# A hybrid attention layer on eight cores: the meta buffer zeroed ahead of one value difference, and part of two heads' keys loaded six tiles earlier

## The chip, the cores and the metric

The kernel runs on the 8 cores of one Trainium2 chip. Every core runs the same program on its own queries; no core waits for another. The metric is the time in microseconds of the slowest core. TensorE is the matmul engine (PE, its weight loads PEld), VectorE is DVE, ScalarE is ACT, GpSimd is POOL, and SyncE (SP, its DMA queue SPq) issues nearly all DMAs.

## What is computed

One layer of a streaming encoder over 2064 positions (16 meta tokens and 2048 frames) of width 1024: a norm, one input projection, three groups of heads (A: the top 256 keys of an indexer, softmax; B: a sliding window; C: stick-breaking), gates, an output projection. The change lies where group C begins. Its mixer, cut to the core:

```python
def stick_breaking_mixer(q, k, v, pos):
    def block(args):
        qb, qpos = args
        z = jnp.einsum('bqhd,bshd->bhqs', qb, k).astype(jnp.float32) * D_HEAD ** -0.5
        causal = (pos[None, :] < qpos[:, None])[None, None]
        sp = jnp.where(causal, jax.nn.softplus(z), 0.0)
        tail = lax.cumsum(sp, axis=3, reverse=True)
        a = jnp.exp(jnp.where(causal, z - tail, -jnp.inf))
        return jnp.einsum('bhqs,bshd->bqhd', a.astype(v.dtype), v)
```

The kernel doesn't form the weights a. It takes sigmoid(-z), forms running products of them from the last key down (the remainders), and multiplies these by differences of neighbouring values, v[s-1] - v[s]. That gives the same sum; the last value is added at the end.

## The kernel before

Positions stand in 17 key tiles: tile 0 is the 16 meta tokens, tile k holds columns 16 + 128(k-1) onward (`key_tile`), so tile 9 begins at column 1040. Each core has two groups of 128 queries, group 1 over all 2064 keys, group 0 over 1040.

**Stages.** The first (`project_tokens`) projects the core's own tokens. The second (`keys_and_choice`) makes the keys of group C (20 products, five for each pair of heads) and its values (17 products, one for each tile), and beside it the indexer's scores and the choice of keys for group A. The third (`stick_breaking`) is group C's mixer, and the last two are the softmax mixers and the output projection. Every matmul of the projections is done in three passes of high and low parts.

**The values' round trip.** Once a value product is made, ScalarE takes it to SBUF (`high_part`), SyncE stores it to `scr["v_c"]` (`store`, L1035), and after the store has landed loads the same rows again, one row earlier, into a ring of four places (`previous_values`, L970 to L975). GpSimd then subtracts (`difference`, L981). The reload for tile k is issued after the store of tile k+1 has been issued, and it waits for the store of tile k to land.

**The seam.** The second stage leaves the products of its last two tiles, 15 and 16 (`LATE = 2`), to the third. There TensorE does them in four parts each, between the score units of steps 0 and 1 (`plan`, "late"). Stage three goes through 16 steps, for each pair of heads group 1 then group 0: steps 0 and 1 are heads 0 and 1 in group 1, 2 and 3 the same heads in group 0, 4 and 5 heads 2 and 3 in group 1, and so on. A step has score units (`fill`, L1561, three in group 1 and two in group 0), ScalarE's sigmoid (`take`, L1624), VectorE's two scans (L1671, L1674), and two steps later the transposes (L1574), the copies to SBUF (`copy_bank`, L1638) and, after an odd step, the products with the value differences (`values`, L1587). These products go by groups of four tiles, and each waits for the difference of its highest tile: the last full group waits for difference 16. The meta tile comes last in each step, and its copy goes to a buffer of its own, `pT_meta`, in which only 16 rows are written; the rest must be zero. Two banks serve all transposes, so a copy that is late stops TensorE's next transposes.

**GpSimd's order.** In the second stage it does differences 0 to 14. In the third it waits for all products, zeroes `pT_meta` (L1532), does the late differences 15 and 16, then multiplies gates. ScalarE's first two meta copies wait for `pT_zeroed`.

**SyncE's order.** Loads for the third stage are placed by hand after the store of a given tile (`load_early`). After tile 8: the first query pairs of both groups. After tile 9: the keys of head 0. Tile 10: the choice of group 1 is stored. Tile 12: the choice of group 0 is stored, head 1's keys and the last 344 columns of head 2 (to `early_in["tail"]`) are loaded. Tile 13: three query pairs. Tile 14: the keys of heads 2 and 3 from column 0 to `TAIL_FROM` (1720), and two query pairs. A head's keys are two loads (`load_stick_keys`, L1404), a high and a low part of 64 rows each. They go into slots 2 and 3 of `h_hi`, the array that also holds the tokens which the value products read; the product of tile k reads that tile's columns of all slots. In the third stage SyncE does the stores of tiles 15 and 16, the reloads 14, 15 and 16, the last 344 columns of head 3, one query pair, the last values, the gates and the keys of heads 4 to 7, and then the loads of the next stage, most of which wait for TensorE's steps (L1526).

TensorE's `fill` waits for all loads of a head, 16 on the semaphore for each.

Of the kernel before, what the change touches and what calls it, by code (L numbers as in the profile page):

```python
# [35 lines left out]
TILES = XT + 1  # L36
# [23 lines left out]
def group_keys(g):  # L60

    return N_META + HALF * (g + 1)


def key_tile(t):

    return (0, N_META) if t == 0 else (N_META + P * (t - 1), P)
# [720 lines left out]
def score_units(g):  # L788

    n = group_keys(g)  # L790
    parts = -(-n // (2 * BANK))
    return [(n // parts * i, n // parts * (i + 1)) for i in range(parts)]


def halves(c0, c1):

    middle = (c0 + c1) // 2
    return [(0, c0, middle), (1, middle, c1)]
# [22 lines left out]
LATE = 2  # L821

SPLIT_HEADS = (2, 3)
TAIL_HEAD = 2
TAIL_FROM = halves(*score_units(1)[-1])[1][1]


def keys_and_choice(nc, ctx, ps, key_weights, last_latents, t, h_hi, h_lo, plain, ki, qi, wi, w_raw, scr, c_stored, places, first_keys, early_in):
# [158 lines left out]
    def load_early(sp, k):  # L987

        if k == 7:
            sp.wait_ge(w_lo_done, len(tiles))  # L990
            sp.dma_start(early_in["hidden"], t["stick_hidden"]).then_inc(early_in["hidden_in"], 16)
        elif k == 8:
            sp.wait_ge(pe_unit, len(units))
            for g in (1, 0):
                load_query_pair(sp, scr["q_c"][g], early_in["queries"][g][0], 0, early_in["q_in"][g][0])
        elif k == 9:
            wait_keys_stored(sp)
            sp.wait_ge(row_read, 1)
            load_stick_keys(sp, scr, 0, first_keys, early_in["kc_in"][0])
        elif k == 10:  # L1000
            store_choice(sp, 1)
        elif k == 12:
            sp.wait_ge(sel_st, 16)
            store_choice(sp, 0)
            load_stick_keys(sp, scr, 1, ki, early_in["kc_in"][1])
            for part in range(2):
                sp.dma_start(early_in["tail"][DH * part:DH * part + DH, :].bitcast(F32),
                             scr["k_c"][part, TAIL_HEAD, :, TAIL_FROM:]).then_inc(early_in["kc_in"][TAIL_HEAD], 16)
        elif k == 13:
            sp.wait_ge(sel_st, 16 * GROUPS)  # L1010
            for m in range(1, HEADS // 2):
                load_query_pair(sp, scr["q_c"][1], early_in["queries"][1][m], m, early_in["q_in"][1][m])
        elif k == 14:
            for h in SPLIT_HEADS:
                load_stick_keys(sp, scr, h, h_hi[:, h, :], early_in["kc_in"][h], 0, TAIL_FROM)
            for m in (1, 2):
                load_query_pair(sp, scr["q_c"][0], early_in["queries"][0][m], m, early_in["q_in"][0][m])

# [85 lines left out]
    @block.gpsimd  # L1104
    def _(pool):

        for n in range(1, len(tiles) - 1):
            pool.wait_ge(w_hi_done, n)
            nc.gpsimd.tensor_tensor(key_weights[:, n % 4, 1], w_raw[:], key_weights[:, n % 4, 0].bitcast(F32),
                                    ALU.subtract).then_inc(w_lo_done, 1)  # L1110


        n = len(tiles) - 1
        pool.wait_ge(w_in, 16 * (n - 1))
        for half in range(2):
            ks = slice(KT // 2 * half, KT // 2 * (half + 1))
            if half == 0:
                pool.wait_ge(first_rows_used, 1)
            else:
                pool.wait_ge(prod_done, KEY_PRODUCTS)  # L1120
            nc.gpsimd.tensor_copy(key_weights[:, n % 4, 0, ks], w_raw[:, ks]).then_inc(w_hi_done, 1)
            pool.wait_ge(w_hi_done, n + half)
            nc.gpsimd.tensor_tensor(key_weights[:, n % 4, 1, ks], w_raw[:, ks], key_weights[:, n % 4, 0, ks].bitcast(F32),
                                    ALU.subtract).then_inc(w_lo_done, 1)

        pool.wait_ge(w_hi_done, n + 1)
        pool.wait_ge(w_lo_done, n + 1)
        nc.gpsimd.memset(w_raw[:, 0:4, :], 0.0).then_inc(meta_zeroed, 1)

        pool.wait_ge(prod_done, KEY_PRODUCTS + PREVIOUS_FROM)  # L1130
        nc.gpsimd.memset(previous_place(0)[0:1], 0.0).then_inc(v_zero, 1)
        for k in range(TILES - LATE):
            difference(pool, k)

    @block.tensor
# [265 lines left out]
def load_stick_keys(sp, scr, h, place, signal, a=0, b=NKEY):  # L1401

    for part in range(2):
        sp.dma_start(place[DH * part:DH * part + DH, a:b].bitcast(F32), scr["k_c"][part, h, :, a:b]).then_inc(signal, 16)  # L1404
# [19 lines left out]
def stick_breaking(nc, ctx, block, ps, seam, t, h_hi, h_lo, plain, ki, key_raw, eye, y_c, scr, places, first_keys, early_in):  # L1424
# [27 lines left out]
    queries, q_in, kc_in = early_in["queries"], early_in["q_in"], early_in["kc_in"]  # L1452
# [24 lines left out]
    def head_keys(h, a, b):  # L1477

        if h == TAIL_HEAD and a >= TAIL_FROM:
            return early_in["tail"][:, a - TAIL_FROM:b - TAIL_FROM]  # L1480
        return kc[h][:, a:b]
# [21 lines left out]
    def _(sp):  # L1503
        for n in range(LATE):
            seam.late_store(sp, n)
        load_stick_keys(sp, scr, 3, kc[3], kc_in[3], TAIL_FROM)
        load_query_pair(sp, scr["q_c"][0], queries[0][3], 3, q_in[0][3])
# [21 lines left out]
    @block.gpsimd  # L1529
    def _(pool):  # L1530
        seam.wait_products_made(pool)
        nc.gpsimd.memset(pT_meta[:], 0.0).then_inc(pT_zeroed, 1)  # L1532
        for n in range(LATE):
            seam.late_difference(pool, n)

        def multiply_gates(i):
            pool.wait_ge(share_done, i + 1)
            nc.gpsimd.tensor_tensor(gates[i], gates[i], gate_share[:], ALU.mult).then_inc(gate_done, 1)


        multiply_gates(0)

        pool.wait_ge(pe_unit, head_scored(WUK_AFTER))
        nc.gpsimd.memset(later["wuk"], 0.0).then_inc(wuk_zero, 1)
        for i in range(1, len(gates)):
            multiply_gates(i)

    @block.tensor
    def _(pe):
        def fill(u):  # L1550
            s, c0, c1 = units[u]
            g, h = steps[s]
            if u >= SLOTS:
                pe.wait_ge(act_unit, u - SLOTS + 1)
            else:
                seam.wait_scores_taken(pe)
            pe.wait_ge(kc_in[h], 64 if h in SPLIT_HEADS else 32)
            pe.wait_ge(q_in[g][h // 2], early_in["q_count"][g][h // 2])
            for half, a, b in halves(c0, c1):
                for part in range(2):  # L1560
                    ins = nc.tensor.matmul(slot(u)[:, half, :], queries[g][h // 2][:, part, h % 2, :], head_keys(h, a, b), start=part == 0, stop=part == 1)  # L1561
            ins.then_inc(pe_unit, 1)

        def transposes(b):
            w, tiles = tr.groups[b]
            if b >= T_BANKS:
                pe.wait_ge(act_T, b - T_BANKS + 1)
            else:
                seam.wait_products_taken(pe, LATE)
            bank = ps[:, 4 + b % T_BANKS, :]  # L1570
            pe.wait_ge(scanned, w + 1)
            for i, k in enumerate(tiles):
                c0, n = key_tile(k)
                ins = nc.tensor.transpose(bank[0:n, P * i:P * i + P], rem[w % REMS][:, c0:c0 + n], eye[:])  # L1574
            ins.then_inc(pe_T, 1)

        def values(n):
            even, odd = both_heads[n]
            w, tiles = tr.groups[odd]
            g, h = steps[w]  # L1580
            pe.wait_ge(act_T, odd + 1)
            if n == 0:
                seam.wait_products_taken(pe, 0)
            seam.wait_differences(pe, max(tiles))
            for i, k in enumerate(tiles):
                for head, b in ((h - 1, even), (h, odd)):
                    ins = nc.tensor.matmul(head_out(ps, g, head), values_place(plain, key_raw, k, head),  # L1587
                                           turned(b)[:, P * i:P * i + P], start=tiles[0] == 1 and i == 0, stop=k == 0)
            ins.then_inc(pe_pv, 1)

        due = []
        for s in range(S + LAG):
            for what, i in plan(s):
                if what == "unit":
                    fill(i)
                elif what == "late":
                    seam.late_product(pe, *i)
                else:
                    for b in i:
                        transposes(b)  # L1600
                        if tr.groups[b][0] % 2:
                            due.append(multiplied[b] - 1)
                    while len(due) > BEHIND or (due and tr.groups[i[-1]][0] % 2 == 0):
                        values(due.pop(0))
        for n in due:
            values(n)
# [932 lines left out]
```

## Time and profile before

| | us |
|---|---|
| median of three runs | 696.84 |
| lowest of them | 695.69 |
| the profiled execution, own time | 698.26 |
| its span (core 1, the slowest) | 696.4 |
| span of the fastest core (2) | 686.7 |
| TensorE busy in the span | 623.3 (90%) |
| VectorE busy | 423.2 (61%) |
| ScalarE busy | 343.3 (49%) |
| GpSimd busy | 110.1 (16%) |

The profile is that of one execution on its slowest core; times in its rows count from the span's start. The execution's own time is 1.86 us more than the span. An engine's busy share is an average over stages with different limits; an idle time only matters on an engine that the end waits for.

### The profile page before, as it was taken

Reading aid. Unit: us, or ns where it says so; the run is one execution under the profiler, and the core shown is the slowest. Engines: PE = TensorE matmul, PEld = TensorE weight load, DVE = VectorE, ACT = ScalarE, POOL = GpSimd, SP = SyncE. Lnnn points to the kernel's source line nnn. Section 1 sums busy time; section 2 is a strip of 40 time slices with the busy share of each in tenths; the row PEclk is TensorE's granted clock in tenths of the full one; section 3 lists DMA queues with packets and bytes.
Section 4 is the critical chain, followed back from the end, with each engine's and each line's share of the span. In section 5 each row is a group of like instructions: output and inputs, shape, how many; then the busy total and the mean of one; then the engine's idle time right before and its main releaser. Section 6 shows DMA issues by size and latency. Waiting matters only on the chain. (4 is left out here: it accounts for less than half of the span.)

```text
span 696.4 us, 11570 instructions; the slowest of 8 cores (686.7 to 696.4 us)
## 1 busy us (share of the span) xinstructions
PE 623.3 (90%) x4427; PEld 556.5 (80%) x4427; DVE 423.2 (61%) x710; ACT 343.3 (49%) x658; POOL 110.1 (16%) x95
## 2 busy tenths in 40 slices
PE   2967999997789999999999996889978989999795
PEld 1867999997788899997788885777766878898674
DVE  4662575547744745799999965286755454434345
ACT  4442655646655644144453123556655746566233
POOL 0231131210002110112004521220042321000000
PEclk9989899999999999999999998899998999999999
DMA  8989866633324261223225679999501200000071
GB/s 223 264 220 218 240 191 218 190 98 114 115 95 142 64 164 62 90 76 104 76 76 177 173 189 241 196 273 237 145 4 30 91 23 11 1 2 1 1 303 61
DMA packets 82516, 90.49 MB, mean 130 GB/s; under 512 B 9007, under 2 KB 69999, under 8 KB 81310
## 3 DMA queue, kind: packets, MB, share of 16 engines
q1 hardware_dynamic: 80046, 82.85, 43.0%
q0 software_dynamic: 2416, 6.91, 3.2%
q8 instruction: 36, 0.59, 0.4%
q14 instruction: 18, 0.15, 0.1%
HBM read 66.18 MB, written 22.50 MB: 127 GB/s over the span
## 5 line engine op out<-in xcount | busy, mean ns | idle before, releaser
L134 PE MATMUL first_ps<-h_hi,key_weights 128*128 128x416 f32 (+1 forms) x320 | 87.4, 355 | 2.4 <-PEq L274 1.9
L1061 PE MATMUL first_ps<-key_weights,h_hi 128*128 128x512 f32 (+1 forms) x272 | 85.3, 395 | 0.2 <-DVE m_stage L1288 0.2
L508 PE MATMUL first_ps<-h_hi 128*128 128x256 f32 (+1 forms) x240 | 72.4, 302 | 8.0 <-DVE p_stage L730 5.6
L508 PE MATMUL first_ps<-h_lo,h_hi 128*128 128x256 f32 (+1 forms) x240 | 70.5, 294 | 0.0
L508 PE MATMUL first_ps<-h_hi,h_lo 128*128 128x256 f32 (+1 forms) x240 | 70.0, 292 | 0.0
L1671 DVE TENSOR_TENSOR_SCAN m_rem<-m_rem,key_raw 128x1024 f32<-128x1024 f32 x16 | 36.6, 2287 | 42.3 <-ACT m_rem L1624 42.3
L134 PEld LDWEIGHTS first_ps<-h_hi,key_weights 128*128 128x128 f32 x320 | 59.7, 191 | 3.2 <-issue 2.9
L1061 PEld LDWEIGHTS first_ps<-key_weights,h_hi 128*128 128x128 f32 (+1 forms) x272 | 49.4, 183 | 13.8 <-issue 0.7
L1241 DVE TENSOR_SCALAR_CACHE_REDUCE plain_ki<-plain_first_keys,m_small 128x2064 f16<-128x2064 f32 x24 | 56.5, 2355 | 0.0
L134 PE MATMUL first_ps<-h_lo,key_weights 128*128 128x416 f32 (+1 forms) x160 | 56.5, 353 | 0.0
L508 PEld LDWEIGHTS first_ps<-h_hi 128*128 128x128 f32 x240 | 47.8, 199 | 9.0 <-issue 6.2
L1175 ACT ACTIVATE plain_qi<-m_row,m_small 128x1040 uint8<-128x1040 f32 x24 | 27.9, 1163 | 54.3 <-DVE m_small L1232 46.0
L1061 PE MATMUL first_ps<-key_weights,h_lo 128*128 128x512 f32 (+1 forms) x136 | 53.4, 392 | 0.0
L508 PEld LDWEIGHTS first_ps<-h_hi,h_lo 128*128 128x128 f32 x240 | 47.9, 199 | 0.0
L508 PEld LDWEIGHTS first_ps<-h_lo,h_hi 128*128 128x128 f32 x240 | 47.5, 198 | 0.0
L1574 PE MATMUL first_ps<-eye,m_rem 128*128 128x128 f32 (+1 forms) x208 | 31.9, 285 | 15.7 <-ACT m_pT_meta L1638 8.7
L1981 PE MATMUL mixed_ps<-h_lo,a_qa 128*128 128x344 f32 (+1 forms) x240 | 43.6, 320 | 0.1
L2119 ACT ACTIVATE a_pT<-mixed_ps 128x512 f32<-128x512 f32 (+1 forms) x56 | 31.1, 595 | 24.9 <-PE mixed_ps L2016 17.0
L1574 PEld LDWEIGHTS first_ps<-eye,m_rem 128*128 128x128 f32 (+1 forms) x208 | 23.7, 141 | 19.9 <-ACT m_pT_meta L1638 9.5
L1170 ACT ACTIVATE first_ps<-first_ps 128x688 f32<-128x688 f32 (+1 forms) x40 | 26.9, 672 | 24.5 <-PE first_ps L1150 23.8
L527 PE MATMUL first_ps<-p_lat_hi,h_hi 128*128 128x192 f32 (+1 forms) x136 | 37.5, 276 | 1.6 <-ACT p_latr L633 1.6
L1981 PEld LDWEIGHTS mixed_ps<-h_lo,a_qa 128*128 128x128 f32 x240 | 34.8, 188 | 4.0 <-issue 1.9
(267 smaller groups left out, 1417.6 us busy)
## 6 DMA issues: line engine op xcount, KB each, us to landing
p_xt<-in_x SPq DMA_DIRECT2D x16, 512.0 KB, 6.8
plain_h_hi<-in_w_own SPq DMA_DIRECT2D x15, 512.0 KB, 6.8
plain_h_lo<-in_w_own SPq DMA_DIRECT2D x15, 512.0 KB, 7.3
s_k_c<-m_stage SPq DMA_DIRECT2D x32, 208.0 KB, 2.3
h_hi<-s_k_c SPq DMA_DIRECT2D x8, 516.0 KB, 13.9
key_raw<-in_w_key SPq DMA_DIRECT2D x8, 512.0 KB, 3.8
s_v_c<-plain_h_lo SPq DMA_DIRECT2D x16, 256.0 KB, 4.1
plain_h_lo<-s_v_c SPq DMA_DIRECT2D x16, 256.0 KB, 4.1
```

Source lines behind the costliest of these rows:

```text
L134: ins = nc.tensor.matmul(bank[:, 0:c1 - c0], w, h, start=k == 0 and j == 0, stop=k == KT - 1 and j == 2, skip_group_check=True)
L508: ins = nc.tensor.matmul(out, w, h, start=k == 0 and j == 0, stop=k == KT - 1 and j == 2)
L527: ins = nc.tensor.matmul(latent_bank(j), h, w, start=d == 0 and i == 0, stop=d == KT - 1 and i == 2)
L1061: ins = nc.tensor.matmul(out, h, w, start=k == 0 and j == 0, stop=k == KT - 1 and j == 2, skip_group_check=True)
L1170: nc.scalar.activation(slot(n), slot(n), ACT.Relu).then_inc(act_unit, 1)
L1175: nc.scalar.activation(junk, row(0), ACT.Sign, scale=-1.0, bias=mids[:, 0, k:k + 1], accum_out=up[:, 0, k:k + 1]).then_inc(counted, 1)
L1241: chain(nc.vector.tensor_scalar(order, row(1), mids[:, 1, k:k + 1], None, ALU.is_ge, ALU.add, accum_out=up[:, 1, k:k + 1]))
L1574: ins = nc.tensor.transpose(bank[0:n, P * i:P * i + P], rem[w % REMS][:, c0:c0 + n], eye[:])
L1671: nc.vector.tensor_tensor_scan(upper[:, ::-1], upper[:, ::-1], hidden[:, ::-1], 1.0, ALU.mult, ALU.max).then_inc(upper_done, 1)
L1981: ins = nc.tensor.matmul(scores_of(u)[:, half, :], qa[:, x, h, q], ca[:, c, a:b], start=j == 0, stop=j == 2)
L2119: nc.scalar.activation(turned(b)[0:n, 0:w], ps[0:n, 4 + b % T_BANKS, 0:w], ACT.Copy).then_inc(act_T, 1)
```

## The change

The second stage's last value difference, that of tile 14, is moved on GpSimd into the third stage, behind the wait for all products and the memset of `pT_meta`. And of the keys of heads 2 and 3, columns 0 to 1039 are loaded after the store of tile 8, ahead of the query loads there, with a wait for the stored keys; after tile 14 only columns 1040 to 1719 remain. Each of these two heads now has six loads in place of four, so `fill` waits for 96.

```diff
+FIRST_PIECE = key_tile(9)[0]
 TAIL_FROM = halves(*score_units(1)[-1])[1][1]
...
         elif k == 8:
+            wait_keys_stored(sp)
+            for h in SPLIT_HEADS:
+                load_stick_keys(sp, scr, h, h_hi[:, h, :], early_in["kc_in"][h], 0, FIRST_PIECE)
             sp.wait_ge(pe_unit, len(units))
...
         elif k == 14:
             for h in SPLIT_HEADS:
-                load_stick_keys(sp, scr, h, h_hi[:, h, :], early_in["kc_in"][h], 0, TAIL_FROM)
+                load_stick_keys(sp, scr, h, h_hi[:, h, :], early_in["kc_in"][h], FIRST_PIECE, TAIL_FROM)
...
-        for k in range(TILES - LATE):
+        for k in range(TILES - LATE - 1):
             difference(pool, k)
...
         seam.wait_products_made(pool)
         nc.gpsimd.memset(pT_meta[:], 0.0).then_inc(pT_zeroed, 1)
-        for n in range(LATE):
+        for n in range(-1, LATE):
             seam.late_difference(pool, n)
...
-            pe.wait_ge(kc_in[h], 64 if h in SPLIT_HEADS else 32)
+            pe.wait_ge(kc_in[h], 96 if h in SPLIT_HEADS else 32)
```

## Rows read from the trace of the kernel before

**Rows 1.** Spans and granted clocks of the cores.

```profile
core 1: 696.4 us, clock 0.974
...
core 6: 693.5 us, clock 0.979
```

**Rows 2.** Waits from 426 to 446: waiter, releaser, us, times, longest.

```profile
PE first_ps L1574 <- ACT m_pT_meta L1638: 8.7, 1, 8.7
ACT m_pT_meta L1638 <- POOL m_pT_meta L1532: 8.6, 1, 8.6
```

**Rows 3.** GpSimd in order of time: start, us, instruction, idle before and releaser.

```profile
424.25 1.29 POOL L981 TENSOR_TENSOR plain_h_lo<-plain_h_lo 128x512 f32<-128x512 f32 x1 [3.85 <-DMA plain_h_lo<-s_v_c]
435.84 1.26 POOL L981 TENSOR_TENSOR plain_h_lo<-plain_h_lo 128x512 f32<-128x512 f32 x1 [10.30 <-DMA plain_h_lo<-s_v_c]
437.04 0.31 POOL L1532 MEMSET m_pT_meta<- 128x256 f32 x1
...
441.72 1.27 POOL L981 TENSOR_TENSOR plain_h_lo<-plain_h_lo 128x512 f32<-128x512 f32 x1 [2.04 <-DMA plain_h_lo<-s_v_c]
```

**Rows 4.** Table of stretches: length, busy by engine, granted clock, DMA share, GB/s.

```profile
380.00:392.00 12.00, 12.00 (x53) 9.78 (x52) 11.65 (x12) 1.20 (x2) 7.69 (x2) 1.00 0.89 219
392.00:400.00 8.00, 8.00 (x36) 6.47 (x35) 7.76 (x8) 1.20 (x2) 2.31 (x2) 1.00 0.33 112
418.00:434.00 16.00, 10.87 (x65) 9.19 (x63) 9.61 (x5) 6.17 (x11) 3.12 (x2) 0.92 1.11 243
432.00:442.00 10.00, 4.23 (x24) 3.91 (x26) 0.00 (x0) 2.54 (x5) 3.07 (x4) 0.51 0.83 189
```

**Rows 5.** TensorE in order of time, the last product's last matmul.

```profile
424.89 0.39 PE L1061 MATMUL first_ps<-key_weights,h_lo 128*128 128x512 f32 x1
```

**Rows 6.** TensorE's weight loads in order of time, with idle before.

```profile
437.76 0.71 PEld L1574 LDWEIGHTS first_ps<-eye,m_rem 128*128 128x128 f32 x4 [8.91 <-ACT m_pT_meta L1638]
...
443.42 0.54 PEld L1561 LDWEIGHTS first_ps<-ki,h_hi 128*128 128x128 f32 x4 [0.17 <-issue]
...
446.94 0.85 PEld L1587 LDWEIGHTS first_ps<-m_pT,plain_h_lo 128*64 128x64 f32 x16 [0.17 <-issue]
...
466.99 0.61 PEld L1561 LDWEIGHTS first_ps<-h_hi,qi 128*128 128x128 f32 x4 [0.17 <-issue]
...
482.55 0.42 PEld L1574 LDWEIGHTS first_ps<-eye,m_rem 128*128 128x128 f32 x4 [0.19 <-ACT m_pT_meta L1638]
...
486.39 0.54 PEld L1561 LDWEIGHTS first_ps<-h_hi 128*128 128x128 f32 x4 [0.17 <-issue]
```

**Rows 7.** SyncE's DMA issues in order of time.

```profile
418.44 2.39 SPq L1404 DMA_DIRECT2D h_hi<-s_k_c  x4
...
423.44 2.37 SPq L1035 DMA_DIRECT2D s_v_c<-plain_h_lo  x1
...
426.99 0.54 SPq L1035 DMA_DIRECT2D s_v_c<-plain_h_lo  x1
434.31 2.51 SPq L975 DMA_DIRECT2D plain_h_lo<-s_v_c  x2
...
441.05 4.94 SPq L1404 DMA_DIRECT2D h_hi<-s_k_c  x8
```

**Rows 8.** DMA landings: tile 15's store, 16's, their reloads, then heads 4 to 7.

```profile
s_v_c<-plain_h_lo SPq DMA_DIRECT2D x1, 256.0 KB, 10.8
...
s_v_c<-plain_h_lo SPq DMA_DIRECT2D x1, 256.0 KB, 9.4
...
plain_h_lo<-s_v_c SPq DMA_DIRECT2D x1, 256.0 KB, 4.0
...
plain_h_lo<-s_v_c SPq DMA_DIRECT2D x1, 256.0 KB, 5.2
...
h_hi<-s_k_c SPq DMA_DIRECT2D x8, 516.0 KB, 13.9
```

**Rows 9.** SyncE's waits from 378 to 400.

```profile
SPq L985 <- DVE plain_ki L1281: 8.6, 1, 8.6
```

## The prediction, made before the changed kernel was run

> **What bounds the kernel now.** I read the granted clocks and spans of the cores first, then the waits by engine in the seam between the second stage (values and choice) and the third (stick-breaking), then each engine's order of time there, the DMA issues with their landings, and last the table of stretches. Core 1 is the slowest, 696.4 us, and core 6 is next with 693.5 [rows 1]. TensorE fills almost every stretch, so only its gaps and its slow clock can be won. The largest gap of the seam is one wait: TensorE sits 8.7 us, and what it waits for is ScalarE's copy into the meta buffer, which itself waits 8.6 us for GpSimd's memset of that buffer [rows 2].
>
> Why is a 0.31 us memset so late? It stands behind the value difference of tile 14 in GpSimd's stream. All products were made by 425.3 (the last product's final matmul starts at 424.89 and takes 0.39) [rows 5], and that is all that the memset itself needs. But GpSimd had finished difference 13 at 425.5, then waited 10.3 us for a DMA, ran difference 14 at 435.84 and the memset at 437.04 [rows 3]. The DMA that it waited for is the reload of the previous rows of tile 14's values. Around it the DMA engines are full: 243 GB/s from 418 to 434 at a busy share over 1 [rows 4], behind four key loads issued at 418.44 and four query loads [rows 7].
>
> The gap costs a second time. The granted clock from 432 to 442 is 0.51, that is mostly the lower level of 1.2 GHz [rows 4], so the work after the gap runs slowly too.
>
> **Part one: the memset ahead of difference 14.** Nothing is added or taken away: the same 15 differences before, 2 after become 14 and 3, and the memset moves between. Its wait for all products now holds up difference 14 too, but that can't start before its DMA lands at 435.8, ten microseconds after the last product; so the added wait costs nothing, unless the DMA becomes more than 10 us faster, and then at most to 425.3 + 0.4. Behind it on GpSimd are only differences 15 and 16. The memset would end at about 425.7, 3 us before ScalarE gets to the first meta copy (437.04 + 0.31, less its 8.6 of waiting, is about 428.8) [rows 2, 3]. So the whole 8.7 us wait goes [rows 2].
>
> To this comes the clock. From the weight load that follows the released meta copy (437.76) to the second unit of that step (443.42) it is 5.66 us. The same place eight steps on, with no long gap ahead, goes from 482.55 to 486.39: 3.84 us [rows 6]. The difference, 1.8 us, I take as the price of the slow clock and of engines that start up again. With no late operand TensorE would thus be 8.7 + 1.8 = 10.5 us earlier at that point.
>
> **What is late next.** The product of transposed weights with values of tiles 13 to 16 starts at 446.94 [rows 6] and needs difference 16, which now ends at 441.72 + 1.27 = 443.0 [rows 3]. It was covered by 3.9 us. Moved up by 10.5, that product wants it at 436.4. If difference 16 did not move at all, TensorE would wait there for 6.6 us and of 10.5 only 3.9 would be left. So the second part decides what the first is worth.
>
> **Part two: 1040 columns of two heads' keys six tiles earlier.** A key load of 64 rows by 1720 columns in float32 is 430 KB; there are four (two heads, high and low part). Now 1040 columns of each (260 KB, 1.04 MB together, 1.065 million bytes) go at tile 8, and 680 columns (170 KB) stay at tile 14. The count of issues at tile 14 stays eight (four keys, four queries), so SyncE spends its 5 us there as before, from 418.44 to the store of tile 15 at 423.44 [rows 7]. What changes is the bytes ahead of that store: 1.065 MB less at 243 GB/s is 4.4 us [rows 4].
>
> The chain to difference 16 is: the store of tile 15 (issued 423.44, landed after 10.8) lets the reload for 15 go at 434.31; the store of tile 16 (issued 426.99, landed after 9.4, thus at 436.4) lets the reload for 16 go; that lands 5.2 us later, at 441.6 [rows 7, 8]. All this waiting is backlog. With 4.4 us taken off, the store of 16 lands at 432.0. Its reload takes between 4.0 (the reload of 15, on a queue then half empty) and 5.2 us [rows 8]; I take 4.6, since the queue behind it has new key loads either way. Then 0.1 and 1.27 for the difference: it ends at 438.0. TensorE wants it at 436.4 and waits 1.6 us. That is short beside the 8.7, and I expect no fall of the clock from it. The ends of this term: no wait (reload at 4.0 and an earlier issue of the store), and 6.6 us (no byte of the backlog really gone).
>
> The rule of the Trainium skill that bears on this term is in "DMA: Bandwidth & Descriptors", section "Bandwidth" (its first table): small transfers move at a lower rate than large ones. Interpolated between its 64 KB and 1 MB rows, as an estimate, four loads would fall from 2.9 to 1.5 us each, 5.6 us in all, which would leave a wait of 0.4 us. The trace's 4.4 stands nearer to this kernel, since its queue shows 243 GB/s where that table has 341.
>
> **What the early pieces cost.** At tile 8 SyncE gets four more issues. Four such issues took 2.4 us at tile 14 [rows 7]. Behind them on SyncE are two pairs of query loads, the store of tile 9 and its reload, and head 0's keys. SyncE waits 8.6 us for the choice before it stores it at tile 10 [rows 9]; that hides the 2.4. The new wait for stored keys is long past, and the one behind it is not new. The bytes meet a busy stretch: 0.89 share from 380 to 392. But from 392 to 400 the share is 0.33 [rows 4], so 8 us times 0.67, 5.4 us of room, takes up the 4.4 us. Head 0's keys are read only at step 0, after all of this. Cost: 0. If that cover were gone, what slips is the reloads for tiles 9 to 12, which no engine but GpSimd waits for then. The early columns 0 to 1039 are those of tiles 0 to 8, whose products are done; the products still to come read from column 1040 on.
>
> Later key loads: heads 4 to 7 are issued from 441.05 and land after 13.9 us in the median [rows 7, 8]; head 4 is first read at 466.99 [rows 6]. TensorE comes 8.9 us earlier and these issues some 4.4 us earlier, so about 12 us of slack become some 7. The loads of the last stage are released by TensorE's own steps and move with it.
>
> **The sum.** 8.7 + 1.8 - 1.6 = 8.9 us. On the profiled execution: span 696.4 - 8.9 = 687.5, and the 1.86 us around it (698.26 against 696.4) make 689.4. The median of the runs shown, 696.84, is 1.4 below the profiled one, so I predict 687.9. Core 6, 2.9 us shorter, would have to win less than 6.0 to take core 1's place as the slowest; it runs the same seam, so I leave the sum with core 1. A gain of 1.3% is within 2%, about what a measurement of this kernel can tell from no change.
>
> **The rivals.**
>
> *The reload chain takes the stall's place.* For it: four query loads and both stores share the queue, and eight cores load at once; if a smaller backlog is only refilled, difference 16 ends between 441 and 443 and the product of tiles 13 to 16 waits 5 to 6.6 us. Against it: the wait is plainly on bytes, since the same kind of reload took 4.0 us where the queue was half empty and the store 10.8 where it was full [rows 8]. Gain 3.9 to 5.5: 691.3 to 692.9. The Trainium skill, "TensorE: Matmul & The Clock Gate", section "HAM oscillation — how this bites in real kernels", says that a DMA wait can drop the clock again so that the work behind it begins slow. As a mechanism here: a wait of 6 us would be followed by the same 1.8 us loss as the present one [rows 6]; then the gain is about 2.1 to 3.7, 693.1 to 694.7. Chance of the chain in both forms 0.2, a third of it with the clock.
>
> *It is given back further on.* The late keys of heads 4 to 7 or another load with a time of its own stops TensorE later. Against it: the 7 us of slack above, and that every later issue waits for TensorE's steps. Time: 695 to 697. Chance 0.07.
>
> *Slower.* TensorE is full in the stretch from 380 on and has no slack there. The new DMA writes go into the same two slots of the key array that the products of tiles 9 to 16 read. If such writes slowed these reads, each of the products up to 426 would be longer, and from 19% on (8.9 us over 46) the change would be a loss; at 25%, 11.5 us, the time would be 699.4. Against it: with the DMA share at 0.89 TensorE does 53 matmuls in 12 us, 4.4 in each, and at 0.33 it does 36 in 8 us, 4.5 in each [rows 4]. Chance 0.04.
>
> *The forecast's own* chance is 0.69, with its own range of 685.5 to 690.5: no residual wait gives 686.3, a wait of 3.5 gives 689.8, and runs of one kernel differ by about 1 us.
>
> **How the numbers follow.** The range from 685.0 to 693.5 holds the forecast and most of the chain's cases; outside are the give-back, the slower one and some of the chain's with the clock, together under 0.2. Faster by over 2% would need 682.9, more than all terms at their best: 0.02. Slower by over 2% is 710.8, beyond the slow rival's price: 0.01. Within 2%: 0.97.
>
> **What would show it.** In the changed profile the memset should stand right after the last product, ahead of difference 14, and no wait of ScalarE on it be left. The clock should stay at its upper level through the seam. The four early loads should land by about 400 with TensorE full beside them. The store of tile 16 should land some 5 us after its issue in place of 9.4, and difference 16 end at about 438.0 on the present scale. TensorE should wait at the value product of tiles 13 to 16 for one to two us. The forecast is wrong if that wait is over 4 us, if a wait on key loads appears from step 4 on, or if the end of the third stage moves up by less than the seam does.

## The result, and the profile after

The changed kernel takes 689.66 us in the median of five runs (689.02 to 691.42), against 697.74 for the kernel before beside it. The ratio of the two is 0.9897, with a 95% interval of 0.9874 to 0.992: about 7.2 us faster, 1.0%, and the interval is well clear of 1. Ratios here compare undisturbed executions only, so they differ a little from the ratio of two medians. The forecast was 687.9, with a range of 685.0 to 693.5.

The spans by core in the changed kernel's profile:

```profile
core 0: 676.1 us, clock 0.988
core 1: 689.0 us, clock 0.981
...
core 6: 677.2 us, clock 0.991
core 7: 687.2 us, clock 0.983
```

Core 1 is again the slowest, 7.4 us shorter than in [rows 1], but core 6 is 16.3 shorter. The cores vary from one execution to the next by several microseconds, and the metric takes the largest of eight. So the experiments below give two more numbers: the mean over all core spans of a kernel's runs, and the length of the seam in one profile, from the last product's start to the first product with the meta buffer, as a mean over the cores.

TensorE, the last product's last matmul (answers [rows 5]), and the last long group of value products in the third stage:

```profile
423.83 0.39 PE L1065 MATMUL first_ps<-key_weights,h_lo 128*128 128x512 f32 x1
...
505.46 3.62 PE L1591 MATMUL first_ps<-m_pT,plain_h_lo 128*64 128x128 f32 x32
```

The last product ends at 424.2, 1.1 us earlier than before. The change has no part in that: it is how this execution came through the first stages (in the mean of the eight cores it ends at 418.9, and at 419.1 before). All positions below are therefore counted from this point (425.3 before).

GpSimd in order of time (answers [rows 3]):

```profile
424.29 0.31 POOL L1536 MEMSET m_pT_meta<- 128x256 f32 x1
427.91 3.30 POOL L982 TENSOR_TENSOR plain_h_lo<-plain_h_lo 128x512 f32<-128x512 f32 x1 [3.31 <-DMA plain_h_lo<-s_v_c]
432.49 1.28 POOL L982 TENSOR_TENSOR plain_h_lo<-plain_h_lo 128x512 f32<-128x512 f32 x1 [1.28 <-DMA plain_h_lo<-s_v_c]
435.09 1.87 POOL L982 TENSOR_TENSOR plain_h_lo<-plain_h_lo 128x512 f32<-128x512 f32 x1 [1.33 <-DMA plain_h_lo<-s_v_c]
```

The memset stands right behind the last product and ahead of difference 14. That difference starts 3.7 us after the last product's end, where it was 10.6. Difference 16 ends 12.7 us after it, where it was 17.7.

The waits from 415 to 446 (answers [rows 2]):

```profile
PE first_ps L1591 <- POOL plain_h_lo L982: 1.7, 1, 1.7
...
PEld first_ps L1578 <- ACT m_pT_meta L1642: 0.2, 1, 0.2
```

The wait of 8.7 us is gone, and in its place stands one of 1.7 on difference 16, at the value product of tiles 13 to 16. On the eight cores it is 0, 0, and 1.3 to 2.3, 1.2 in the mean; before, the eight had 7.0 to 8.8 on the meta buffer.

Weight loads in order of time (answers [rows 6]):

```profile
427.94 0.42 PEld L1578 LDWEIGHTS first_ps<-eye,m_rem 128*128 128x128 f32 x4 [0.15 <-ACT m_pT_meta L1642]
...
431.78 0.54 PEld L1565 LDWEIGHTS first_ps<-ki,h_hi 128*128 128x128 f32 x4 [0.17 <-issue]
...
437.08 0.88 PEld L1591 LDWEIGHTS first_ps<-m_pT,plain_h_lo 128*64 128x64 f32 x16 [1.95 <-issue]
...
457.14 0.61 PEld L1565 LDWEIGHTS first_ps<-h_hi,qi 128*128 128x128 f32 x4 [0.17 <-issue]
...
476.51 0.54 PEld L1565 LDWEIGHTS first_ps<-h_hi 128*128 128x128 f32 x4 [0.17 <-issue]
```

From 427.94 to 431.78 it is 3.84 us, where it was 5.66. At 437.08, 457.14 and 476.51 TensorE is 9.86, 9.85 and 9.88 us ahead of its old times; less the 1.1 from the stages before, the seam gave 8.8 and step after step kept it.

SyncE's issues (answers [rows 7]), and then landings: the early pieces, the stores of tiles 15 and 16, the reload of 16 (answers [rows 8]):

```profile
378.00 2.56 SPq L1408 DMA_DIRECT2D h_hi<-s_k_c  x4
...
416.27 2.34 SPq L1408 DMA_DIRECT2D h_hi<-s_k_c  x4
...
421.23 0.60 SPq L1039 DMA_DIRECT2D s_v_c<-plain_h_lo  x1
...
424.89 0.55 SPq L1039 DMA_DIRECT2D s_v_c<-plain_h_lo  x1
427.12 1.68 SPq L976 DMA_DIRECT2D plain_h_lo<-s_v_c  x2
...
433.51 6.95 SPq L1408 DMA_DIRECT2D h_hi<-s_k_c  x8
```

```profile
h_hi<-s_k_c SPq DMA_DIRECT2D x4, 260.0 KB, 6.0
...
s_v_c<-plain_h_lo SPq DMA_DIRECT2D x1, 256.0 KB, 5.8
...
s_v_c<-plain_h_lo SPq DMA_DIRECT2D x1, 256.0 KB, 3.5
...
plain_h_lo<-s_v_c SPq DMA_DIRECT2D x1, 256.0 KB, 6.5
```

The stores land after 5.8 and 3.5 us, where they took 10.8 and 9.4. Issuing the store of tile 15 takes 0.60 us in place of 2.37.

The table of stretches (answers [rows 4]; the last number but two is the granted clock, then DMA share and GB/s):

```profile
380.00:392.00 12.00, 12.00 (x54) 9.72 (x53) 11.82 (x7) 1.20 (x2) 2.03 (x2) 1.00 1.10 240
392.00:400.00 8.00, 8.00 (x36) 6.49 (x35) 7.65 (x12) 1.20 (x2) 2.67 (x2) 1.00 0.82 223
418.00:434.00 16.00, 15.79 (x129) 13.47 (x128) 9.95 (x6) 8.71 (x18) 8.56 (x5) 1.00 0.95 220
432.00:442.00 10.00, 8.16 (x77) 7.02 (x77) 4.94 (x3) 5.09 (x10) 3.15 (x2) 1.00 0.95 217
```

The early keys fill the two stretches from 380 to 400 (shares of 1.10 and 0.82 for 0.89 and 0.33), and TensorE does 54 and 36 matmuls in them, where it did 53 and 36. The four pieces landed after 6.0 us. In the seam the clock of core 1 stays at 1.00, the upper level, where it was 0.51 from 432 to 442. The one core where it falls is core 7, which waits longest on difference 16 (2.3 us, up to 434.73). Just behind that wait it has:

```profile
435.00:439.00 4.00, 4.00 (x30) 3.51 (x27) 0.00 (x0) 1.49 (x3) 0.00 (x0) 0.57 1.09 253
```

TensorE waits for no DMA in the third stage, on any core. The keys of heads 4 to 7 are issued from 433.51 and land after 13.5 us in the median, ahead of their first use at 457.14.

### The profile page after: what moved, and what is told of

Its sections match the earlier page's. It is cut to its first block and busy times, and to the rows that moved or that the text cites. A ratio compares the mean times of both kernels' runs of the same rounds, so it can differ in the third digit from the quotient of the medians.

```text
span 689.0 us, 11575 instructions; the slowest of 8 cores (676.1 to 689.0 us)
## 1 busy us (share of the span) xinstructions
PE 622.3 (90%) x4427; PEld 556.4 (81%) x4427; DVE 423.4 (61%) x710; ACT 342.7 (50%) x658; POOL 110.7 (16%) x95
## 5 line engine op out<-in xcount | busy, mean ns | idle before, releaser
L1113 POOL TENSOR_TENSOR key_weights<-key_raw,key_weights 128x1024 fp32r<-128x1024 f32 x6 | 14.5, 2425 | 146.7 <-ACT key_weights L1170 146.7
L527 PE MATMUL first_ps<-p_lat_hi,h_lo 128*128 128x192 f32 (+1 forms) x136 | 37.2, 273 | 0.0
## 6 DMA issues: line engine op xcount, KB each, us to landing
h_hi<-s_k_c SPq DMA_DIRECT2D x8, 516.0 KB, 13.5
```

Source lines behind the costliest of these rows:

```text
L527: ins = nc.tensor.matmul(latent_bank(j), h, w, start=d == 0 and i == 0, stop=d == KT - 1 and i == 2)
```

## The experiments

Four kernels first: each part alone, the change again, and a version that moves two more loads. Each is compared with the kernel before in five rounds.

**The memset alone.**

```diff
-        for k in range(TILES - LATE):
+        for k in range(TILES - LATE - 1):
...
-        for n in range(LATE):
+        for n in range(-1, LATE):
```

> Only the memset ahead of difference 14; the keys of heads 2 and 3 stay in one piece at tile 14. Theory (each part does its own share; what is late next is the reload chain to difference 16, and it is late by the bytes of the queue): ScalarE's wait on the memset is gone, but difference 16 ends some 17.5 us after the last product as in the kernel before, so TensorE waits 5 to 7 us at the value product of tiles 13 to 16. Gain against before 3 to 5 us on each core; 1.8 less if the clock falls again behind that wait. Rival (the memset alone did it, the early keys are idle weight): a wait of about 1.7 us as in the changed kernel and a gain of 7 to 9 us.

Measured: ratio 0.9979 (0.9957 to 1.0), so by the time alone the gain of 1.5 us is hardly told from none; mean of the core spans 686.6 for 689.7 before, 3.1 less. TensorE waits at the value product of tiles 13 to 16 for 3.9 to 6.4 us, 5.1 in the mean. On core 1, the waits, the weight loads and the stretch behind:

```profile
PE first_ps L1587 <- POOL plain_h_lo L981: 6.3, 1, 6.3
```

```profile
439.56 1.60 PEld L1587 LDWEIGHTS first_ps<-m_pT,plain_h_lo 128*64 128x64 f32 x16 [6.55 <-issue]
```

```profile
440.00:444.00 4.00, 4.00 (x27) 3.51 (x24) 0.00 (x0) 1.12 (x2) 0.00 (x0) 0.50 1.07 277
```

The stall has only moved: 8.7 us on the meta buffer have become 6.3 on difference 16. The clock is at 0.50 behind it, and the same 16 weight loads take 1.60 us where they take 0.85 at full clock. The seam is 4.0 us shorter in the mean of the cores (18.4 for 22.4), but the start of the next stage, counted from the last product, only 2.5 (91.9 for 94.3). The theory holds in its form with the loss to the clock, though the waits of four cores lie below its 5 us; the rival falls. That a wait brings the clock down for the work behind it is what the Trainium skill says in "TensorE: Matmul & The Clock Gate", section "HAM oscillation — how this bites in real kernels", and this trace agrees with its 0.50.

**The early keys alone** (the changed kernel, with the two ranges of differences as before).

```diff
-        for k in range(TILES - LATE - 1):
+        for k in range(TILES - LATE):
...
-        for n in range(-1, LATE):
+        for n in range(LATE):
```

> Only the early piece of the keys; the memset stays behind difference 14. Theory by the prediction's own term (1.065 MB at 243 GB/s, 4.4 us): the reload for tile 14 lands 4.4 us earlier, ScalarE waits 4 us for the memset in place of 8.6, no wait at difference 16, gain 4 to 6 us. Variant (the changed kernel's trace shows difference 14 start 3.9 us after the last product in place of 10.6, thus 6.6 earlier): ScalarE waits 2 to 3.5 us, gain 6 to 8. Rival (the keys' part does nothing by itself): gain under 2 us.

Measured: ratio 0.992 (0.989 to 0.995), 5.6 us; mean of the core spans 683.7, 6.0 less. The wait on the meta buffer is 0 to 3.8 us by core, 2.4 in the mean. Core 6, the slowest, first its wait, then GpSimd:

```profile
PE first_ps L1578 <- ACT m_pT_meta L1642: 3.8, 1, 3.8
```

```profile
425.61 3.08 POOL L982 TENSOR_TENSOR plain_h_lo<-plain_h_lo 128x512 f32<-128x512 f32 x1 [3.85 <-DMA plain_h_lo<-s_v_c]
428.63 0.31 POOL L1536 MEMSET m_pT_meta<- 128x256 f32 x1
```

The larger part of the gain is the keys'. The time lies in the theory's 4 to 6 us, while the waits lie lower than its 4 us: the reload does come earlier by more than 4.4 us, but difference 14 now takes 3.08 us in place of 1.26 and keeps the memset waiting. The rival falls.

**The change again.**

> The changed kernel once more, for the mean over the eight cores beside the slowest. Theory: the seam gives each core 8 to 10 us, and the mean of the eight spans falls by about that, while the slowest core falls by 7 to 9, since which core is slowest and how late its first stage ends changes from one execution to the next. Rival (something in the later stages gives 2 us back on every core): the mean of the spans falls by 7 or less.

Measured: ratio 0.9885 (0.9854 to 0.9916); mean of the core spans 681.3, and 681.8 in the five runs of the first measurement, against 689.7 before: 8.4 and 7.9 us less. The slowest core fell by 7.7 and 6.4 (mean of the runs' slowest: 687.0 and 688.3 for 694.7). So the mean core wins some 8 us, and the slowest a little less. The mean is above the rival's 7, but at the foot of the theory's 8 to 10 and in one of the two cases just below it; the slowest core's 6.4 is below the theory's 7 to 9. The seam is 8.7 and 9.3 us shorter in the two profiles (13.7 and 13.1 for 22.4); at the last meta product of the third stage 7.9 and 8.8 are left.

**Two query pairs moved as well.**

```diff
         elif k == 14:
             for h in SPLIT_HEADS:
                 load_stick_keys(sp, scr, h, h_hi[:, h, :], early_in["kc_in"][h], FIRST_PIECE, TAIL_FROM)
-            for m in (1, 2):
-                load_query_pair(sp, scr["q_c"][0], early_in["queries"][0][m], m, early_in["q_in"][0][m])
...
-        load_query_pair(sp, scr["q_c"][0], queries[0][3], 3, q_in[0][3])
+        for m in (1, 2, 3):
+            load_query_pair(sp, scr["q_c"][0], queries[0][m], m, q_in[0][m])
```

> The changed kernel with two query pairs of group 0 (heads 2 to 5; four loads of 128 KB, 2.5 us of SyncE) moved from tile 14 to behind the reloads of tiles 15 and 16. Theory (difference 16 is late by what stands ahead of its stores and reloads, bytes and issues alike): the chain runs up to 2 us earlier and the remaining wait of 1.7 us at the value product goes to 0 to 0.5; gain against the changed kernel 1 to 2 us. Rival A (the chain is by now set by the landing times of an almost empty queue): the wait stays over 1 us, no gain. Rival B (the moved queries are late for step 6): a new wait on a DMA at the units of step 6, slower than the changed kernel.

Measured: ratio 0.9871 (0.9844 to 0.9899), mean of the core spans 680.8. The wait is 0 on all eight cores, as the theory said, and the seam 12.4 us on each of them; rival A falls. No wait on a DMA has come at step 6, so rival B falls too. GpSimd on core 0:

```profile
420.98 0.31 POOL L1535 MEMSET m_pT_meta<- 128x256 f32 x1
423.16 1.28 POOL L982 TENSOR_TENSOR plain_h_lo<-plain_h_lo 128x512 f32<-128x512 f32 x1 [1.87 <-DMA plain_h_lo<-s_v_c]
426.39 2.75 POOL L982 TENSOR_TENSOR plain_h_lo<-plain_h_lo 128x512 f32<-128x512 f32 x2 [1.95 <-DMA plain_h_lo<-s_v_c]
```

In the seam this gains 0.7 to 1.3 us over the changed kernel's two profiles. In the time of the whole kernel the step isn't resolved: the two intervals overlap, and the mean of the core spans differs by 0.5 to 1.0 with an uncertainty of about 0.5 on each. The theory's 1 to 2 us are not shown.

The next three ask what the chain is late by, and when the memset's place matters; three rounds each.

**Half of the early piece.**

```diff
-FIRST_PIECE = key_tile(9)[0]
+FIRST_PIECE = key_tile(5)[0]
```

> The changed kernel with 528 columns in the early piece in place of 1040 (1192 stay at tile 14): half of the bytes come back into the queue, 0.52 MB or 2.2 us at 243 GB/s. Theory (difference 16 is late by the bytes ahead): TensorE's wait at the value product of tiles 13 to 16, 0 to 2.3 us by core in the changed kernel and 3.9 to 6.4 with the memset alone, lies between: 2 to 4.5 us on each core; mean of the spans 1.5 to 3 us over the changed kernel's. Rival (a threshold: the queue either drains in time or not): the wait equals that of one of the two ends.

Measured: ratio 0.993 (0.9904 to 0.9956), mean of the core spans 683.5. The wait is 1.4 to 3.7 us, 2.5 in the mean. Core 1:

```profile
PE first_ps L1591 <- POOL plain_h_lo L982: 3.7, 1, 3.7
```

So with 0, 528 and 1040 columns early the mean wait is 5.1, 2.5 and 1.2 us: it goes with the bytes, and the half dose lies between the two ends, so the rival of a threshold falls. 1.065 MB take off 3.9 us, 2.6 of them by the first half and 1.3 by the second. That two cores are at zero by then explains only a small part of this; the rest is open.

**The memset and the late queries, keys in one piece.**

```diff
-        for k in range(TILES - LATE):
+        for k in range(TILES - LATE - 1):
...
-        for n in range(LATE):
+        for n in range(-1, LATE):
...
-            for m in (1, 2):
-                load_query_pair(sp, scr["q_c"][0], early_in["queries"][0][m], m, early_in["q_in"][0][m])
...
+        for m in (1, 2, 3):
+            load_query_pair(sp, scr["q_c"][0], queries[0][m], m, q_in[0][m])
```

> The kernel before with the memset moved and the two query pairs behind the late reloads, but all 1720 columns of keys at tile 14. The queries are 0.52 MB (2.2 us) and four issues (2.5 us of SyncE). Theory by bytes alone: the wait falls from the 3.9 to 6.4 us of the memset-only kernel by 2.2 to 1.7 to 4.2. If SyncE's issue time counts as well (the store of tile 15 is issued 2.5 us earlier): by up to 4.7, to 0 to 2. Rival (queries are cheap, keys alone matter): the wait stays at 4 to 6.

Measured: ratio 0.993 (0.9906 to 0.9953), mean of the core spans 684.1. The wait is 2.3 to 4.8 us, 3.1 in the mean; 4.1 on core 1:

```profile
PE first_ps L1586 <- POOL plain_h_lo L981: 4.1, 1, 4.1
```

That is 2.0 us less than with the memset alone, for 0.52 MB at 243 GB/s, 2.2 us. Bytes are enough to explain it, though the longest wait is above the forecast 4.2; SyncE's 2.5 us of issue time, also saved, bring nothing on top that shows. The rival (queries are cheap) falls by the mean, since six of the eight cores wait less than 4 us.

**Early keys and late queries, memset behind difference 14.**

Against the kernel with late queries above:

```diff
-        for k in range(TILES - LATE - 1):
+        for k in range(TILES - LATE):
...
-        for n in range(-1, LATE):
+        for n in range(LATE):
```

> The early keys and the late queries together, with the memset left behind difference 14. Theory (the memset's place matters only while difference 14 is late): difference 14 ends 3.5 us after the last product, ScalarE asks for the buffer at about the same time, so the wait on the memset is 0 to 1 us and the time is within 1.5 us of the kernel with late queries and the moved memset. Rival (the memset's place is worth its share in any case): slower by 2 us or more than that kernel.

Measured: ratio 0.9871 (0.9819 to 0.9924), mean of the core spans 680.3, beside 680.8 with the memset ahead. The wait on the meta buffer is 0.2 to 1.3 us on five cores and none on three, of which one waits 1.3 us on difference 16; the seam is 13.0 us in the mean for 12.4. Once the queue is light, the memset's place is worth 0.6 us in the seam and nothing that the time shows. The rival's 2 us fall by the seam and by the mean of the spans; the ratio's interval is too wide to exclude them.

## Why the prediction was right, and where it missed

**The cause of the stall** was right: a memset held in GpSimd's order by a reload, and the reload held by bytes. Each part alone shows its half: moved out of that order, the memset's wait goes and the chain's comes; with bytes taken off, the wait shrinks where it is. In the length of the seam the two parts' gains are 4.0 and 5.9, 9.9 in sum, for 8.7 to 9.3 together.

**The clock term** was right to the digit of the rows: 3.84 us from the released copy to the next unit, 1.8 less than before, with the clock at 1.00. "I expect no fall of the clock" behind the wait that is left held on core 1, but not on core 7 (0.57 from 435 to 439).

**The wait that is left** was forecast as 1.6 us and is 1.7 on core 1. Its total is better than its terms. The store of tile 16 was to land at 432.0, 6.7 us after the last product; it landed 4.2 after it (424.89 + 3.5), 2.5 us sooner. But its reload took 6.5 us in place of 4.6, and difference 16 took 1.87 in place of 1.27. The errors cancel: difference 16 was forecast to end 12.7 us after the last product, and did. That match is luck. Of the 2.5 us in the first, 1.0 is an earlier issue of the store, which I missed: SyncE had been held for 2.37 us in issuing the store ahead of it and now needs 0.60. The other 1.5 is the landing, 3.5 us in place of 9.4 - 4.4 = 5.0. The term "1.065 MB is 4.4 us" is near to the 3.9 us of wait that these bytes take off in the mean of the eight cores, where two cores have no wait left to lose. For the reload of tile 14 it was too small: difference 14, which starts on it, came 6.9 us sooner. The small-transfer figures of the Trainium skill ("DMA: Bandwidth & Descriptors", section "Bandwidth") would, as an estimate, have left 0.4 us of wait. Core 1 waits 1.7 us, but since errors cancel in that number it does not decide between the two rates.

**The cost of the early pieces** was put at 0 and is 0: on core 1 the products with the values' weights run from 326.0 to 424.7 before and from 325.0 to 423.6 after. That rules out the slower rival too.

**The chain as a rival** (gain 2.1 to 5.5 us, chance 0.2) did not come for the whole change, but it is just what the memset alone does: 1.5 us by the ratio, 3.1 by the mean of the spans, with the clock's loss in it as described.

**The size** is where it missed: 8.9 us forecast, 7.2 measured, 8.2 in the mean of the core spans. The step that failed is the one from the seam to the end. The sum carries 8.9 us unchanged to the end, as if all work behind the seam only moved, and "I leave the sum with core 1" takes one core for the slowest of eight. One of the prediction's own signs of being wrong did come: the end of the third stage was to move up by no less than the seam, and on core 1 it moved up by 7.2 us where the seam gave 8.8. In the changed kernel the group of 32 products at 505.46 takes 3.62 us. The kernel before has it so:

```profile
515.33 1.97 PE L1587 MATMUL first_ps<-m_pT,plain_h_lo 128*64 128x128 f32 x32
```

The difference is the clock. In the changed kernel it is at 0.50 from 506 to 508, behind a short wait of 1.7 us on a scan that both kernels have:

```profile
506.00:508.00 2.00, 2.00 (x22) 2.00 (x20) 0.11 (x1) 0.63 (x1) 1.14 (x1) 0.50 0.03 8
```

Two more such falls follow in the last stages of core 1:

```profile
638.00:642.00 4.00, 3.75 (x36) 3.58 (x37) 0.00 (x0) 0.89 (x3) 0.00 (x0) 0.57 0.02 4
652.00:656.00 4.00, 4.00 (x11) 3.12 (x11) 0.69 (x1) 0.43 (x1) 0.00 (x0) 0.57 0.68 210
```

The three cost 1.65, 1.7 and 1.55 us, read from how far the same products are ahead of their old times. The start of the next stage gives back 2.5: its first group is 1.7 shorter, since the fall that it had is gone, and the wait ahead of that group is 0.8 shorter. So of 9.9 us at 476.51, 1.1 of them from the first stages, 7.4 are left at the end.

That is core 1 and not the rule. In the mean of the eight cores the seam gave 8.7 us in this profile and 9.3 in the second one, and 8.5 are left at the end in both: the falls behind the seam have moved rather than grown in number (18 before on the eight cores, up to 20 us from the end, and 20 and 14 in the two profiles). In the profile of the kernel before, the eight cores go from their first to their last product with the meta buffer in 69.3 to 69.4 us. In the changed kernel four cores take the same and the other four, core 1 among them, 70.7 to 71.0; in its second profile two cores are longer (70.8 and 72.0). With the late queries, where no core waits on difference 16, five cores are longer (70.6 to 72.3), so the wait that is left in the seam is not what these falls need. And the slowest core of an execution stands further above the mean: 6.5 and 5.7 us in the two measurements of the changed kernel, for 5.0 before. Why the clock falls there on some cores and not on others is not settled, and no run here was made for it.

## What to carry to other kernels

When a cheap instruction is waited for long, read the order of its own engine: what stands ahead of it, and what that waits for. Before moving it, work out which operand comes next on the same chain, since the move alone may hand most of the stall to that one; here it kept 1.5 us of 8.7 in the time, 3.1 in the mean of the cores. In this kernel's full DMA queue the delay of a small urgent transfer went with the bytes ahead of it, so loads that had room earlier or later than the tight place were better out of it. And a forecast for the slowest of eight cores should allow for falls of the clock further on, also behind waits that the change doesn't touch.

## What the runs showed of the hardware that was not expected

GpSimd's differences and VectorE's scans hold each other up. Difference 14 took 3.30 us from 427.91, with VectorE's scans of the changed kernel running:

```profile
427.85 2.29 DVE L1675 TENSOR_TENSOR_SCAN m_rem<-m_rem,key_raw 128x1024 f32<-128x1024 f32 x1 [1.41 <-ACT m_rem L1628]
430.17 1.08 DVE L1678 TENSOR_TENSOR_SCAN m_rem<-m_rem,c_zero 128x16 f32<-128x16 f32 x1
```

In the kernel before, the difference at 435.84 had VectorE idle and took 1.26 [rows 3], and the same short scan took 0.25:

```profile
431.23 0.25 DVE L1674 TENSOR_TENSOR_SCAN m_rem<-m_rem,c_zero 128x16 f32<-128x16 f32 x1
```

In these rows the two look as if they took turns: the long scan, which was first, takes its usual 2.29 us, difference 14 ends 1.07 after it, and the short scan ends 0.04 after the difference. So moving GpSimd's work earlier made it slower, by up to 2 us for one operation, since it then met the scans. Difference 16's 1.87 us fits this, with a scan that ended 0.82 into it. And on core 1 SyncE's issue of the store of tile 15 took 2.37 us in the kernel before and 2.15 with the memset alone, where all the bytes stood ahead of it, and 0.58 to 0.60 in the changed kernel, with half the early piece, and with the late queries, whether the keys were early or not.
